# Experts' feed-forward: the first act between the weight conversions, accumulators opened by the first down product, silu's table loaded ahead of the expert loop

**Profiler page.** How to read it: one execution, slowest core, us unless ns; L and a number is a source line. 1 busy time by engine, 2 the same in 40 slices (tenths; PEclk the granted TensorE clock), 3 DMA queues, 4 the chain that set the end, 5 groups by cost and what they waited for, 6 DMA issues and landing times.

```text
span 1850.7 us, 25275 instructions
## 1 busy us (share of the span) xinstructions
PE 1805.6 (98%) x8776; PEld 1482.8 (80%) x8776; DVE 1377.1 (74%) x1239; ACT 1118.1 (60%) x931; POOL 49.9 (3%) x55
## 2 busy tenths in 40 slices
PE   8999999999999999899999999999999999999997
PEld 8978877888798888688878878878788788788786
DVE  5767855445466687568888888888888888888887
ACT  4564444343445643547777677767677676777775
POOL 2001110000000011200000000000000000000000
PEclk9999999999999999979999999999999999999999
DMA  9543445555545444449989999999899899899992
GB/s 304 180 154 121 159 150 192 174 191 186 159 137 169 150 142 155 147 138 367 351 318 356 340 333 363 331 333 363 316 360 356 313 360 363 309 369 330 338 349 111
DMA packets 207450, 478.40 MB, mean 258 GB/s; under 512 B 7904, under 2 KB 12128, under 8 KB 207280
## 3 DMA queue, kind: packets, MB, share of 16 engines
q1 hardware_dynamic: 206288, 474.10, 73.2%
q0 software_dynamic: 1120, 3.73, 0.7%
HBM read 476.75 MB, written 1.05 MB: 258 GB/s over the span
## 4 chain that ended last, share of the span: by engine, by line
PE 89%; ACT 5%; DVE 2%; issue 2%; ACTq 0%; DVEq 0%; POOL 0%
PE PB L552 20%; PE PB L554 20%; PE PB L553 20%; PE MB L552 7%; PE MB L554 7%; PE MB L553 7%; ACT w_hi L1021 3%; PE PB L899 2%; PE MB L721 2%; DVE w_lo L1349 1%; PE MB L956 1%; PE MB L957 1%; PE MB L699 1%; PE PB L575 1%; ACT L1223 0%
## 5 line engine op out<-in xcount | busy, mean ns | idle before, releaser
L1349 DVE TENSOR_TENSOR w_lo<-raw,w_hi 128x2048 fp32r<-128x2048 f32 x456 | 1025.5, 2270 | 286.7 <-ACT w_hi L1021 284.1
L1021 ACT ACTIVATE w_hi<-raw 128x2048 fp32r<-128x2048 f32 x456 | 864.9, 1901 | 258.1 <-PE PB L554 214.9
L552 PE MATMUL PB<-w_hi,e_hi 128*128 128x512 f32 x896 | 356.5, 398 | 0.9
L553 PE MATMUL PB<-w_lo,e_hi 128*128 128x512 f32 x896 | 353.8, 395 | 0.0
L554 PE MATMUL PB<-w_hi,e_lo 128*128 128x512 f32 x896 | 353.8, 395 | 0.0
L552 PE MATMUL PB<-w_hi,hT_hi 128*128 128x512 f32 (+2 forms) x608 | 232.9, 383 | 1.4 <-issue 1.4
L554 PE MATMUL PB<-w_hi,hT_lo 128*128 128x512 f32 (+2 forms) x608 | 229.7, 378 | 0.0
L553 PE MATMUL PB<-w_lo,hT_hi 128*128 128x512 f32 (+2 forms) x608 | 229.5, 377 | 0.0
L552 PE MATMUL MB<-w_hi,aT_hi 128*128 128x512 f32 x560 | 226.5, 405 | 1.6 <-DVE aT_lo L1353 1.6
L554 PE MATMUL MB<-w_hi,aT_lo 128*128 128x512 f32 x560 | 221.0, 395 | 0.0
L553 PE MATMUL MB<-w_lo,aT_hi 128*128 128x512 f32 x560 | 220.9, 395 | 0.0
(11 more groups left out here) (296 smaller groups left out, 1714.1 us busy)
## 6 DMA issues: line engine op xcount, KB each, us to landing
raw<-in_moe_w_gate SPq DMA_DIRECT2D x112, 1024.0 KB, 6.9
raw<-in_moe_w_up SPq DMA_DIRECT2D x112, 1024.0 KB, 6.6
raw<-in_moe_w_down SPq DMA_DIRECT2D x112, 1024.0 KB, 7.0
raw<-in_w_in SPq DMA_DIRECT2D x51, 1024.0 KB, 5.1
raw<-in_ffn_w_gate SPq DMA_DIRECT2D x14, 1024.0 KB, 5.1
raw<-in_ffn_w_up SPq DMA_DIRECT2D x14, 1024.0 KB, 5.1
raw<-in_ffn_w_down SPq DMA_DIRECT2D x14, 1024.0 KB, 4.9
raw<-in_w_branch SPq DMA_DIRECT2D x8, 1024.0 KB, 4.9
```

Of the source, the lines that this page charges most:

```text
L552: pe.matmul(out, lhs[0], rhs[0], start=first, stop=False)
L553: pe.matmul(out, lhs[0], rhs[1], start=False, stop=False)
L1021: act_e.activation(w_hi[slot_of(u)][:, 0:n], raw[u % RAW][:, 0:n], ACT.Copy).then_inc(hi_made, 1)
L1349: v.tensor_tensor(w_lo[slot_of(u)][:, 0:n], raw[u % RAW][:, 0:n], w_hi[slot_of(u)][:, 0:n].bitcast(F32), ALU.subtract).then_inc(lo_made, 1)
```

**Timings so far.**

| | before |
|---|---|
| median of three runs | 1852.18 us (1850.61 to 1854.81) |
| profiled execution, its own time | 1852.76 us |
| its span | 1850.7 us |
| TensorE matmul (PE) busy | 1805.6 us, 98% |
| TensorE weight load (PEld) busy | 1482.8 us, 80% |
| VectorE (DVE) busy | 1377.1 us, 74% |
| ScalarE (ACT) busy | 1118.1 us, 60% |
| GpSimd (POOL) busy | 49.9 us, 3% |
| moved by DMA | 478.40 MB, mean 258 GB/s |

**Task.**

```python
def swiglu(h, w_gate, w_up, w_down):
    return (jax.nn.silu(h @ w_gate) * (h @ w_up)) @ w_down

def moe_ffn(h, router, w_gate, w_up, w_down):
    logits = (h @ router).astype(jnp.float32)
    top_val, top_idx = lax.top_k(logits, TOP_K)
    top_w = jax.nn.softmax(top_val, axis=-1)
    gate = jnp.einsum("bske,bsk->bse", jax.nn.one_hot(top_idx, N_EXPERTS, dtype=jnp.float32), top_w)
    out = jnp.zeros(h.shape, jnp.float32)
    for e in range(N_EXPERTS):
        out = out + gate[..., e:e + 1] * swiglu(h, w_gate[e], w_up[e], w_down[e]).astype(jnp.float32)
    return out.astype(h.dtype)
```

**Modification.** TensorE: the clearing matmuls are gone; the first chunk of the loop is written out ahead of it, and its down products open the MB banks with the start flag. VectorE: the first chunk's act stands ahead of the fourth conversion instead of behind it. ScalarE: one silu of a single column stands ahead of the loop over experts.

```diff
-            def down(u, turns, c, tiles, final):
+            def down(u, turns, c, tiles, final, opens=False):
...
                                 last = product(MB[2 * t + cc][:, :], (aT_hi[:, 2 * i + k, ts], aT_lo[:, 2 * i + k, ts]),
-                                               (hi[:, k, cs], lo[:, k, cs]), False,
+                                               (hi[:, k, cs], lo[:, k, cs]), opens and i == 0 and k == 0,
                                                final and i == 1 and k == 1)
...
-            def clear(tiles):
-
-                for t in range(tiles):
-                    for cc in range(2):
-                        pe.matmul(MB[2 * t + cc][:, :], zeros_r[:, :],
-                                  hT_hi[:, 0:2, :].rearrange("p a b -> p (a b)"), start=True, stop=False)
+            def ffn_chunk(u0, o, c, src, tiles, opens):
+
+                pe.wait_ge(silu_made, c)
+                wide(u0 + 4, o, 0, src, tiles)
+                pe.wait_ge(aT_lo_made, c * 2)
+                wide(u0 + 6, o, 2, src, tiles)
+                down(u0 + 8, o, c - 1, tiles, False, opens)
 
             def ffn_loop(u0, turns, c0, src, tiles):
 
-                with pe.Fori(1, NF) as j:
-                    o = turns + (j - 1)
-                    c = c0 + j
-                    pe.wait_ge(silu_made, c)
-                    wide(u0 + 4, o, 0, src, tiles)
-                    pe.wait_ge(aT_lo_made, c * 2)
-                    wide(u0 + 6, o, 2, src, tiles)
-                    down(u0 + 8, o, c - 1, tiles, False)
+                ffn_chunk(u0, turns, c0 + 1, src, tiles, True)
+                with pe.Fori(2, NF) as j:
+                    ffn_chunk(u0, turns + (j - 1), c0 + j, src, tiles, False)
 
             def dense():
                 wide(FFN0, 0, 0, (hT_hi, hT_lo), NT, 1)
-                clear(NT)
                 wide(FFN0 + 2, 0, 2, (hT_hi, hT_lo), NT)
...
                     scatter(job)
-                    clear(1)
                     turn_act(NF + job * NF, 1)
...
+            act_e.activation(warm[:, :], zeros_r[:, 0:1].bitcast(F32), ACT.Silu)
             with act_e.Fori(0, n_pass) as ps:
                 with act_e.Fori(0, NE) as e:
...
                 for i in range(4):
                     if i == 2 and third:
                         third()
+                    if i == 3:
+                        take_act(u0 + 3, turns, c0, tiles)
                     if i or tiles == NT:
                         ahead(u0 + i, turns)
-                take_act(u0 + 3, turns, c0, tiles)
                 if fifth:
                     fifth()
                 take_turned(c0, None, tiles)
```

**Outcome.** The edit hardly moved the run time (-0.49%).

| | before | after |
|---|---|---|
| median | 1852.18 us (1850.61 to 1854.81) | 1843.37 us (1842.81 to 1845.89) |
| ratio to before | | 0.9951 (95% interval 0.9941 to 0.9962) |
| span of the profiled execution | 1850.7 us | 1840.7 us |
| ScalarE busy, instructions | 1118.1 us, 931 | 1100.4 us, 917 |
| VectorE busy | 1377.1 us | 1377.2 us |

The change made the kernel faster by 8.8 us, a little less than forecast. The two spans differ by 10.0 us, but 1.1 us of that lies ahead of the feed-forward, where nothing changed, so the trace too gives 8.9 us for the change.

What follows compares the result with a forecast made beforehand. The prediction took TensorE to bound the kernel in the experts. It kept 1.1 us per expert, 9 us for eight, plus 0.9 us in the dense layer: 10 us, so 1842 us, with a range of 1836 to 1848.5 us.

Steps and rivals of the forecast that it cites:

- VectorE's queue as the limit one step later: At the second chunk's first up unit, VectorE's conversion ends at 1340.1, TensorE comes at 1339.1 and waits 1.0 us per expert.
- The dense layer's clears: In the dense layer, removing four clearing matmuls gives 0.9 us; its act does not move.
- The table loads counted as 0.3 us: On ScalarE, one or both 1.28 us loads per expert go, bringing TensorE to the scatter perhaps 0.3 us earlier.
- 1.79 us per expert for clears and act's wait: On TensorE, the 1.79 us from an expert's first clearing matmul to the first act's transposes goes.
- The moved act counted as a gain: On VectorE, the first act precedes the fourth conversion, so TensorE's transposes lose their 1.16 us wait for it.
- The other side, transfers near saturation: In the experts, TensorE outruns nearly saturated transfers: nothing left or a little lost, 1853 us; no difference 0.11, slower 0.04.
- steps along TensorE's list: In the experts, 1.79 us and perhaps 0.3 us gained, 2.1 us together; after a 1.0 us wait 1.1 us stay.

**Why the prediction was nearly right in its time and wrong in its parts.**

The main cause of the gain: the two table loads of ScalarE per expert (1.28 us each) are gone. With only the one silu ahead of the loop, which removes them, and everything else as before, the kernel took 1839.74 us against 1852.1 us before; the whole change without that line took 1849.03 us, and the whole change 1843.37 us. The traces agree, in time per expert, read from the one-hot matrix pick_back that is made once for each: 128.6 us before, 126.9 us with that line alone, 127.6 us after, 128.3 us with all but that line.

The loads reach TensorE through VectorE, whose conversions wait for ScalarE's copies. The timeline of DVE before, where a conversion waits behind the first load; behind the second the next one waits 1.03 us:

```profile
1323.13 2.28 DVE L1349 TENSOR_TENSOR w_lo<-raw,w_hi 128x2048 fp32r<-128x2048 f32 x1
1326.31 2.29 DVE L1349 TENSOR_TENSOR w_lo<-raw,w_hi 128x2048 fp32r<-128x2048 f32 x1 [0.90 <-ACT w_hi L1021]
```

and the same conversions with only that line added:

```profile
1317.95 4.49 DVE L1350 TENSOR_TENSOR w_lo<-raw,w_hi 128x2048 fp32r<-128x2048 f32 x2
...
1323.20 4.51 DVE L1350 TENSOR_TENSOR w_lo<-raw,w_hi 128x2048 fp32r<-128x2048 f32 x2 [0.37 <-ACT w_hi L1021]
1327.63 0.68 DVE L1755 TENSOR_TENSOR act<-silu_g,PB 128x512 f32<-128x512 f32 x1
```

The two gaps of 0.90 and 1.03 us have become none and 0.37 us, 1.56 us less, and TensorE goes from an expert's first matmul to the first up product of its second chunk in 19.78 us instead of 21.41 us, 1.63 us less. That is less than the 2.57 us of the two loads, because ScalarE's silu then waits 0.96 us for the gate product, which it did not do before.

- VectorE's queue as the limit one step later: right. The prediction let TensorE wait 1.0 us per expert at the first up unit of the second chunk; the trace after shows 1.00 us. (Its terms put that unit's conversion at 1340.0, not at the 1340.1 it states.) It kept 1.1 us per expert; 0.99 us were measured, 7.9 us for eight instead of 9 us.
- The dense layer's clears, 0.9 us forecast: they took 0.92 us in the trace before, and 7.9 + 0.9 = 8.8 us is the measured difference of the medians. Sum forecast: 10 us; the likeliest time 1842 us against 1843.37 us.
- The table loads counted as 0.3 us, in TensorE's earlier arrival at the scatter: the step that failed. That arrival is right as far as it goes (from an expert's first matmul to the scatter 11.68 us before, 11.30 us after), but it is the small part. The loads also delayed VectorE's conversions. With the loads alone removed, the act started 1.65 us after the scatter's first matmul, against 2.88 us before, and the whole is worth 1.66 us per expert, more than the 1.1 us forecast for everything. With clears and act changed as well, the loads are still worth 0.7 us per expert (128.3 to 127.6 us).
- 1.79 us per expert for clears and act's wait: they did go, and the prediction saw that 1.0 us would be given back. It did not see how little is left. With the loads kept, removing the clears and moving the act give 0.3 us per expert (128.6 to 128.3 us). With the loads gone and the act in its old place, the clears give nothing in the experts, as an expert took 126.9 us with them and without: TensorE reached the second chunk's first up product 19.78 and 19.76 us after its first matmul.
- The moved act counted as a gain: with the loads gone it costs. It has to wait for the last up product, and VectorE idles 0.88 us for it, with a conversion ready behind it. With the act put back behind that conversion, and the rest of the change kept, the kernel took 1840.05 us, beside 1844.58 us for the whole change; in the traces seven experts took 888.1 us against 893.0 us, so 0.7 us per expert.
- The other side, transfers near saturation: not seen. In the traces before and after, no wait of TensorE, VectorE or ScalarE in the experts ends at a transfer, and the moved data per time rose from 343 to 345 GB/s in the same stretch of the experts (820 to 1808 us). With VectorE's four adds of the scattered output moved behind the next two conversions, the time stayed (1843.76 us), but the wait that took the place of the old one was again for VectorE, which came to that unit 1.7 us after ScalarE had finished its half.

So the sum came out because its steps along TensorE's list hold for the whole change taken together. What its parts are worth it had wrong, and that it came within 1.4 us of the median says nothing for them: with the one silu alone an expert takes 126.9 us, less than the 127.6 us of the whole change.

**What to carry to other kernels.**

When an engine waits for another, follow that one's queue back to its own idle gaps before moving work about: here VectorE's gaps came from ScalarE's table loads, and one instruction ahead of a loop was worth more than all the reordering. Work removed in front of a wait is worth nothing until the wait is gone, and an instruction moved ahead in an in-order queue blocks what stands behind it when its input is not there yet. Here VectorE's list did better in the order in which it idled less than in the order in which the most urgent result came first.

**What the runs showed of the hardware.**

A table load was made twice in each pass through the expert loop, first ahead of a plain copy and then ahead of the first silu, although copies and silu alternated in the rest of the pass without a load. With one silu ahead of the loop all sixteen went. Why the loads stood there no run shows. The Trainium skill (ScalarE: Activation LUTs, Table sets: the hidden batching unit) says that cheap functions such as copy are part of every set; the trace agrees, as copies behind a silu go on with no load between them.

A load cost ScalarE its 1.28 us and hardly more; the timeline of ACT before, around the two loads of one expert:

```profile
1321.04 1.92 ACT L1021 ACTIVATE w_hi<-raw 128x2048 fp32r<-128x2048 f32 x1
...
1324.27 1.92 ACT L1021 ACTIVATE w_hi<-raw 128x2048 fp32r<-128x2048 f32 x1
1326.21 1.28 ACT L1223 ACT_TABLE_LOAD   x1
1327.50 0.60 ACT L1223 ACTIVATE silu_g<-PB 128x512 f32<-128x512 f32 x1
```

From the end of one copy (1322.96) to the start of the next (1324.27) it is 1.31 us, and the same from the copy to the silu. The Trainium skill (ScalarE: Activation LUTs, What ACT_TABLE_LOAD costs) gives 1283 ns for the load, which agrees, and a drain of about 1380 ns besides, about 2.66 us for a switch; of the drain nothing shows here, and the measurement decides.
